# First key unit in three passes, later gate columns, output rows in slots of 30, 16 and 32, weight pieces as two transfers

### What does this kernel compute?

```python
h  = rmsnorm(x) * (1 + scale1(c)) + shift1(c)
pb, pc, ph, q, k, v, z, a, bb, ga, gb = split(h @ w_in)
ya = (pb * dwconv3(pc * ph)) @ w_a_out
q, k, v = silu(conv4(q, k, v));  q, k = l2norm(q), l2norm(k)
g, beta = -exp(a_log) * softplus(a + dt_bias), sigmoid(bb)
o  = rmsnorm(gated_delta_rule(q, k, v, g, beta)) * silu(z)
x  = x + gate1(c) * ((sigmoid(ga) * ya + sigmoid(gb) * (o @ w_b_out)) @ w_o)
h  = rmsnorm(x) * (1 + scale2(c)) + shift2(c)
x  = x + gate2(c) * (relu(h @ w_ff1)**2 @ w_ff2)
y  = rmsnorm(x) * (1 + scale_f(c)) + shift_f(c)
```

### What does the change do?

The gate columns are fetched and copied later and their products made after the first unit. The first unit's products go in three passes over the features: hi weights with hn_hi, lo weights with hn_hi, hi weights with hn_lo. hn_lo moves from GpSimd to VectorE, and the first splits move. The gates' later steps, and the copy of the per-token rows, come one unit later. y is stored as rows 0 to 29, 30 to 45 and 46 to 77. Every ring piece is fetched as two transfers of 64 partitions. The diff, cut to its core:

```diff
-    raw_fills = [16 * raw_place[:i + 1].count(raw_place[i]) for i in range(N_PIECES)]
+    raw_fills = [32 * raw_place[:i + 1].count(raw_place[i]) for i in range(N_PIECES)]
...
+    OUT_ROWS = ((0, 2 * SSTEP - 16), (2 * SSTEP - 16, 2 * SSTEP), (2 * SSTEP, R))
     def rows_out(eng, s, q):
-        r = fresh(s)
-        eng.dma_start(t_out["y"][tokens(s), q * QT:(q + 1) * QT], hn2[SR * q + r.start:SR * q + r.stop, s, :])\
-            .then_inc(S["y_out"], 16)
+        a, b = OUT_ROWS[s]
+        first = SR * q + a - s * SSTEP
+        eng.dma_start(t_out["y"][a:b, q * QT:(q + 1) * QT], hn2[first:first + b - a, s, :]).then_inc(S["y_out"], 16)
...
-            sp.dma_start(raw_piece(i), piece_source(i)).then_inc(raw_full[raw_place[i]], 16)
+            for h in range(2):
+                lanes = slice(64 * h, 64 * h + 64)
+                sp.dma_start(raw_piece(i)[lanes], piece_source(i)[lanes]).then_inc(raw_full[raw_place[i]], 16)
...
     GpSimd
-        with nc.allow_non_contiguous_dma(reason="16 columns"):
-            pool.dma_start(ab_c[:, :, :], by_k(w_in)[:, :, C_AB:C_AB + 16]).then_inc(S["ab_in"], 16)
...
-        for f in range(KT):
-            pool.wait_ge(S["h_hi"], f + 1)
-            pool.tensor_tensor(hn_lo[:, f, :], xT[:, f, :], hn_hi[:, f, :].bitcast(F32), ALU.subtract).then_inc(S["h_split"], 1)
+        pool.wait_ge(S["ada_used"], KT)
+        with nc.allow_non_contiguous_dma(reason="16 columns"):
+            pool.dma_start(ab_c[:, :, :], by_k(w_in)[:, :, C_AB:C_AB + 16]).then_inc(S["ab_in"], 16)
...
     TensorE, first unit
             for k in range(KT):
-                pe.wait_ge(S["h_ready"], k + 1)
-                last = T_.matmul(B2[0:NAB, :], ab_w[:, k, :], xT[:, k, :], start=(k == 0), stop=(k == KT - 1))
...
-                w = piece(pos_of_unit(pr, k // 4))
+                pe.wait_ge(S["hi_done"], k // 4 + 1)
                 pe.wait_ge(S["h_hi"], k + 1)
                 for t in range(2):
-                    exact(pair(u)[:, t, :], [(p[:, k % 4, t * P:(t + 1) * P], hn_hi[:, k, :]) for p in w], k == 0, False)
+                    T_.matmul(pair(u)[:, t, :], parts(k, 0)[:, t * P:(t + 1) * P], hn_hi[:, k, :], start=k == 0, stop=False)
             for k in range(KT):
-                w = piece(pos_of_unit(pr, k // 4))
+                pe.wait_ge(S["lo_done"], k // 4 + 1)
+                for t in range(2):
+                    T_.matmul(pair(u)[:, t, :], parts(k, 1)[:, t * P:(t + 1) * P], hn_hi[:, k, :], start=False, stop=False)
+            for k in range(KT):
                 pe.wait_ge(S["h_split"], k + 1)
...
-            if pr == 6:
+            if pr == 4:
+                gate_rows()
+            elif pr == 7:
                 token_rows()
...
     ScalarE
         act.wait_ge(S["ada_used"], 2 * KT)
+        split(0)
         for f in range(KT):
...
-            if f in (1, 3, 5):
-                split(f // 2)
+            if f in (3, 7):
+                split(f // 4 + 1)
...
     VectorE
             STT(xT[:, f, :], mask[:, :], sh1[:, f:f + 1], xT[:, f, :], ALU.mult, ALU.add).then_inc(S["h_ready"], 1)
-            if f in (3, 5, 7):
-                split((f - 3) // 2)
+        split(0)
+        split(1)
+        for f in range(KT):
+            dve.wait_ge(S["h_hi"], f + 1)
+            TT(hn_lo[:, f, :], xT[:, f, :], hn_hi[:, f, :].bitcast(F32), ALU.subtract).then_inc(S["h_split"], 1)
+        split(2)
```

More of the change, by code:

```diff
@@ L230, in build @@
             "hi_done lo_done w_used",
-            "q_tok q_conv q_squares q_sums cq_done xp_ready conv_done acc_free sq_ready ss_done ab_ready ab_in_sb row_a row_v beta_masked tok_t tok_done",
+            "q_tok q_conv q_squares q_sums cq_done xp_ready ab_w_done conv_done acc_free sq_ready ss_done ab_ready ab_in_sb row_a row_v beta_masked tok_t tok_done",
             "nss_done nln_done nrm_ready dd_done dec_done kbe_done qd_done kkqk_ready at_done nb_done mt_done "
@@ L544, in _ @@
             pool.dma_start(bias[0:H, 1:2], A["a_log"].rearrange("l h -> h l")).then_inc(S["gate_in"], 16)
-        pool.wait_ge(S["ab_in"], 16)
-        pool.tensor_copy(ab_w[:, :, 0:8], ab_c[:, :, 0:8])
-        pool.tensor_copy(ab_w[:, :, 32:40], ab_c[:, :, 8:16]).then_inc(S["pool_ready"], 1)
         for p in range(2):
@@ L571, in _ @@
         pool.memset(bias[:, 6:7], 0.0).then_inc(S["pool_ready"], 1)
-        for f in range(KT):
-            pool.wait_ge(S["h_hi"], f + 1)
-            pool.tensor_tensor(hn_lo[:, f, :], xT[:, f, :], hn_hi[:, f, :].bitcast(F32), ALU.subtract).then_inc(S["h_split"], 1)
+        pool.wait_ge(S["ada_used"], KT)
+        with nc.allow_non_contiguous_dma(reason="16 columns"):
+            pool.dma_start(ab_c[:, :, :], by_k(w_in)[:, :, C_AB:C_AB + 16]).then_inc(S["ab_in"], 16)
+        pool.wait_ge(S["ab_in"], 16)
+        pool.tensor_copy(ab_w[:, :, 0:8], ab_c[:, :, 0:8])
+        pool.tensor_copy(ab_w[:, :, 32:40], ab_c[:, :, 8:16]).then_inc(S["ab_w_done"], 1)
         pool.wait_ge(S["row_a"], 3)
@@ L622, in _ @@
         decays(0)
-        pool.wait_ge(S["h_split"], KT)
+        pool.wait_ge(S["h_ready"], KT)
         pool.tensor_copy(own_h[:, :, :], xT[:, :, W0:NS]).then_inc(S["own_copied"], 1)
@@ L741, in first_unit, with parts @@
             u = f"QKV{pr}"
+            def parts(k, lo):
+                return (hi_at, lo_at)[lo][part_place[k // 4]].rearrange("p (k c) -> p k c", k=4)[:, k % 4, :]
             unit_start(u)
-            pe.wait_ge(S["pool_ready"], 1)
             for k in range(KT):
-                pe.wait_ge(S["h_ready"], k + 1)
-                last = T_.matmul(B2[0:NAB, :], ab_w[:, k, :], xT[:, k, :], start=(k == 0), stop=(k == KT - 1))
-                if k == KT - 1:
-                    last.then_inc(S["ab_ready"], 1)
-                w = piece(pos_of_unit(pr, k // 4))
+                pe.wait_ge(S["hi_done"], k // 4 + 1)
                 pe.wait_ge(S["h_hi"], k + 1)
                 for t in range(2):
-                    exact(pair(u)[:, t, :], [(p[:, k % 4, t * P:(t + 1) * P], hn_hi[:, k, :]) for p in w], k == 0, False)
+                    T_.matmul(pair(u)[:, t, :], parts(k, 0)[:, t * P:(t + 1) * P], hn_hi[:, k, :], start=k == 0, stop=False)
             for k in range(KT):
-                w = piece(pos_of_unit(pr, k // 4))
+                pe.wait_ge(S["lo_done"], k // 4 + 1)
+                for t in range(2):
+                    T_.matmul(pair(u)[:, t, :], parts(k, 1)[:, t * P:(t + 1) * P], hn_hi[:, k, :], start=False, stop=False)
+            for k in range(KT):
                 pe.wait_ge(S["h_split"], k + 1)
                 for t in range(2):
-                    last = T_.matmul(pair(u)[:, t, :], w[0][:, k % 4, t * P:(t + 1) * P], hn_lo[:, k, :], start=False, stop=k == KT - 1)
+                    last = T_.matmul(pair(u)[:, t, :], parts(k, 0)[:, t * P:(t + 1) * P], hn_lo[:, k, :], start=False, stop=k == KT - 1)
                 if k % 4 == 3:
@@ L784, in kv_unit, with gate_rows @@
                 T_.matmul(B1[:, 0:2], ident[:, :], ident[:, 0:2], start=True, stop=True).then_inc(S["ada_part"], 1)
+        def gate_rows():
+            pe.wait_ge(S["ab_w_done"], 1)
+            pe.wait_ge(S["h_ready"], KT)
+            for k in range(KT):
+                last = T_.matmul(B2[0:NAB, :], ab_w[:, k, :], xT[:, k, :], start=(k == 0), stop=(k == KT - 1))
+            last.then_inc(S["ab_ready"], 1)
         def square_sums(n):
@@ L1205, in _ @@
         for pr in KV_UNITS[:-1]:
-            if pr == 4:
+            if pr == 5:
                 gates(0)
-            elif pr == 5:
+            elif pr == 6:
                 gates(1)
@@ L1456, in key_norms @@
             V_.memset(stat[:, 20:21], 0.0).then_inc(S["s_done"], 1)
-            dve.wait_ge(S["pool_ready"], 2)
+            dve.wait_ge(S["pool_ready"], 1)
             decay(0)
@@ L1475, in _ @@
             if pr == 8:
-                key_norms()
-            elif pr == 7:
                 dve.wait_ge(S["tok_t"], 1)
                 V_.tensor_copy(tokv[:, :, :], B2[:, 0:NCH * 12].rearrange("p (c q) -> p c q", q=12)).then_inc(S["tok_done"], 1)
+                key_norms()
         for f in range(2 * KV_UNITS[-2] - 8 + PARTS, N_KV):
```

### What does the profiler show before the change?

One profiled execution on the slowest core, in us unless ns is written; L12 is line 12 of the kernel. 1 busy time (PEld: TensorE's weight loads), 2 busy tenths in 40 slices (PEclk: granted clock), 3 DMA queues, 4 the chain that ended last, 5 costly groups with the idle time before them and its releaser, 6 DMA issues.

```text
span 564.0 us, 16372 instructions; the slowest of 8 cores (552.0 to 564.0 us)
## 1 busy us (share of the span) xinstructions
PE 481.2 (85%) x7461; PEld 322.1 (57%) x7461; DVE 204.4 (36%) x320; ACT 130.9 (23%) x249; POOL 74.8 (13%) x135
## 2 busy tenths in 40 slices
PE   0755998899999797998998699979899969999980
PEld 0512366677777564665666466656566658576650
DVE  0005525634465555475376126512450130000011
ACT  5733234724434021110400011110321121100100
POOL 6404600200000221014103110322000000000000
PEclk9965899799999988898999999989999979999995
DMA  8995248656697799857666855597338969999900
GB/s 213 295 325 176 69 127 263 187 168 195 204 268 237 257 285 340 298 156 210 219 217 162 257 188 151 183 327 218 131 83 287 317 243 300 324 311 335 374 17 23
DMA packets 43523, 126.08 MB, mean 224 GB/s; under 512 B 4341, under 2 KB 15262, under 8 KB 43454
## 3 DMA queue, kind: packets, MB, share of 16 engines
q1 hardware_dynamic: 40324, 120.28, 66.5%
q0 software_dynamic: 1344, 3.64, 3.2%
q10 hardware_dynamic: 1786, 1.11, 0.9%
HBM read 124.09 MB, written 0.92 MB: 222 GB/s over the span
## 4 chain that ended last, share of the span: by engine, by line
PE 72%; DVE 9%; DMA 7%; issue 5%; SPq 3%; ACT 2%; DVEq 0%; ACTq 0%
PE gp L941 27%; PE gp L667 14%; PE dp L941 7%; DMA ada_w<-in_ada_w 4%; PE dp L865 4%; SPq L477 3%; PE dp L874 2%; PE dp L685 2%; PE dp L911 1%; PE dp L876 1%; PE dp L899 1%; PE dp L746 1%; PE dp L924 1%; PE gp L685 1%; DMA raw<-in_ada_w 1%
## 5 line engine op out<-in xcount | busy, mean ns | idle before, releaser
L941 PE MATMUL gp<-raw,own_h 128*32 128x256 f32 x1344 | 93.2, 408 | 5.2 <-issue 5.2
L667 PE MATMUL gp<-hn_hi,w_hi 128*128 128x512 f32 x128 | 55.0, 429 | 7.0 <-DVE w_lo L1371 7.0
L941 PEld LDWEIGHTS gp<-raw,own_h 128*32 128x32 f32 x1344 | 40.8, 115 | 34.7 <-issue 14.4
L667 PE MATMUL gp<-hn_hi,w_lo 128*128 128x512 f32 x128 | 52.0, 406 | 0.0
L667 PE MATMUL gp<-hn_lo,w_hi 128*128 128x512 f32 x112 | 45.3, 404 | 0.0
L941 PE MATMUL gp<-raw,hT 128*32 128x256 f32 x768 | 44.5, 389 | 0.8 <-issue 0.4
L941 PE MATMUL dp<-raw,f 128*32 128x256 f32 x768 | 43.0, 379 | 0.0
L1516 DVE TENSOR_TENSOR mm<-mm,dp 128x256 f32<-128x256 f32 x36 | 13.7, 418 | 80.2 <-PE dp L876 80.2
L941 PEld LDWEIGHTS gp<-raw,hT 128*32 128x32 f32 x768 | 34.4, 113 | 10.1 <-issue 1.8
L667 PEld LDWEIGHTS gp<-hn_hi,w_hi 128*128 128x128 f32 x128 | 25.0, 196 | 25.9 <-DVE w_lo L1371 10.5
L1412 DVE SCALAR_TENSOR_TENSOR acc<-xp,vecs,acc 128x512 f32<-128x512 f32 x48 | 39.1, 814 | 1.7
(11 more groups left out here) (264 smaller groups left out, 647.7 us busy)
## 6 DMA issues: line engine op xcount, KB each, us to landing
raw<-in_w_in SPq DMA_DIRECT2D x72, 512.0 KB, 6.0
raw<-in_w_ff SPq DMA_DIRECT2D x64, 512.0 KB, 10.0
raw<-in_ada_w SPq DMA_DIRECT2D x32, 512.0 KB, 5.6
ada_w<-in_ada_w SPq DMA_DIRECT2D x16, 512.0 KB, 24.0
raw<-in_final_ada_w SPq DMA_DIRECT2D x16, 512.0 KB, 6.8
raw<-in_w_a_out SPq DMA_DIRECT2D x8, 512.0 KB, 5.5
raw<-in_w_b_out SPq DMA_DIRECT2D x8, 512.0 KB, 6.7
raw<-in_w_o SPq DMA_DIRECT2D x8, 512.0 KB, 5.4
```

Of the source, the lines that this page charges most:

```text
L667: last = T_.matmul(out, lhs, rhs, start=start and n == 0, stop=stop and n == len(pairs) - 1)
L941: last = T_.matmul(out[SR * q:SR * q + SR, s, :], lhs[:, s * SSTEP:s * SSTEP + SR], w[:, q * QT:(q + 1) * QT], start=start and s % 2 == 0, ...
```

### What were the times without the change?

| what | before |
|---|---|
| time, median of 3 | 569.0 us (565.0 to 571.15) |
| the profiled execution: time, span of its slowest core | 565.75 us, 564.0 us |
| spans of the 8 cores | 552.0 to 564.0 us |
| TensorE busy | 481.2 us, 85% |
| VectorE, ScalarE, GpSimd busy | 204.4, 130.9, 74.8 us |
| moved | 126.08 MB, mean 224 GB/s |

### What was expected?

TensorE was taken as the bound from about 79 us on, with a slow chain ahead of it from 49 us. 569 us less 9 for the first unit and 6 for the tail gave 554 us, range 546 to 562.

### What happened to the run time?

Change in run time: +6.1%.

The changed kernel takes 603.82 us (median of 4 runs, 601.54 to 611.04) against 570.08 us of the kernel before in the same job: a ratio of 1.061, 95% interval 1.0502 to 1.0718. It is 6% slower. (The TensorE row in the time line of before is miscopied above; the profile has 0755998899999797998998699979899969999980. Nothing rests on it.)

A forecast was written before the change was run, and what follows sets the result against it.

The forecast's parts named there:

- The first unit: TensorE's path at 49 to 79 us: second unit 7 us earlier plus 2 us of shorter stalls, 9 us carried through.
- The step that failed: On every weight transfer: two transfers a piece leave bytes and row sizes alone, so they were given nothing.
- a way to the slower side: Last blocks: half-height transfers move a fifth less, some 20 us back, about 574 us; slower by over 1% had chance 0.04.
- shorter stalls behind w_lo: Second unit: the two stalls, 2.26 and 1.47 us, may shrink as gate products give the ring time; 2 us taken.
- the 72 forecast: Start of TensorE's second unit: near 72 us instead of 78.63, put at 7 us earlier.
- the slow shift adds: VectorE, first unit: 1250 ns a tile from splits between and GpSimd's hn_lo alongside; about 0.65 us without a neighbour.
- The sums of the chain: First unit: eight shift adds at about 0.65 us, two splits at 1.23 us, eight hn_lo at about 0.63 us.
- The stores: Tail after the last hn2: 23-row transfers look serialised on one DMA engine; slots of 30, 16 and 32 end 6 us earlier.

### Why was the prediction wrong?

The prediction was 554 us, from 546 to 562, with 89% on faster; measured were 603.82 us, 6.1% slower than before.

**The step that failed** was to give the two transfers a piece nothing, because bytes and row sizes stay as they are. They do, and so does the number of 4 KB packets; what changes is how long each takes, 159 ns before and 274 after. The main cause of the measured outcome is that every weight transfer writes 64 neighbouring partitions, the lower or the upper half. With one transfer of 128 partitions put back the changed kernel takes 557.91 us, 45.9 us less. With two transfers of the even and the odd partitions it takes 556.34 us, so neither the number of transfers nor their size is it. With the slow lower and upper halves, but the weight rows read in the order of the fast variant, it takes 602.5 us (598.94 and 606.06), so what decides is where SBUF is written, not where HBM is read. And the halves added to the kernel before, alone, take it from 571.91 to 621.55 us.

That all 16 DMA engines crowd into one half at the same time fits this but is not shown. In 480 to 540 us of the changed kernel the 32 completions of a piece's two halves, one for each engine and half, spread over 3.1 us (median), where engines in step would need the 1.1 us of one half at 242 GB/s. Nor is the price fixed: in 560 to 575 us, with the DMA engines full of the same transfers, three of the 8 cores moved 296 to 312 GB/s and the other five 246 to 255. The cause of that is open.

The Trainium skill states a mechanism that fits in "SBUF — State Buffer", section "Door 1: The DMA port swizzle": partitions 0 to 63 reach only 8 of the 16 ports through which DMA writes SBUF, 64 to 127 the other 8, and a transfer to 64 partitions was measured there at 196 GB/s against 328 to 128. The traces here agree in direction: 242 GB/s in a stretch with the DMA engines full, against 317 before. It is not a halving, and 242 lies above the page's 196; here the measurement decides. That it is these ports follows from the page, while the runs show that the choice of partitions decides. The Trainium skill's "DMA: Bandwidth & Descriptors", section "Rules for kernel authors", advises against two transfers to disjoint halves of the partitions because they serialize; here lower and upper halves cost the kernel before 8.9%, even and odd ones cost nothing that the time shows.

**Where the loss arises.** Medians of 8 cores from the traces, the changed kernel against the same with one transfer a piece put back:

| stage | one transfer | two halves | longer by |
|---|---|---|---|
| to the end of the key and value units | 176.6 us | 188.1 us | 11.5 us |
| chunk steps, to the first product of the output weights | 230.0 us | 246.0 us | 16.0 us |
| output products, to the first of the feed-forward | 43.3 us | 48.3 us | 5.0 us |
| feed-forward, to the last hn2 | 93.3 us | 112.6 us | 19.3 us |
| stores | 4.0 us | 4.0 us | 0 |

The rows add up to 51.8 us and not to 45.9, as the traced execution of the changed kernel was its longest, 611.04 us. The halves added to the kernel before, alone, lengthen the same stages by 11.3, 16.6, 8.0 and 17.4 us (traced at 621.62 us against 565.75).

The prediction had named a way to the slower side, half-height transfers that move a fifth less in the last blocks, for 20 us. That much is about what the feed-forward stage lost. What it left out is everything ahead: the ring feeds every stage. In the chunk steps the DMA share rose from 0.69 to 0.85 (medians of 8 cores) and TensorE's gaps grew by some 8 us; the profile names no DMA wait there, so that the weights are behind it follows from the runs, which differ in nothing else. The prediction gave this way far too little weight: it had taken it as a remote chance, where it was the outcome.

**The first unit: mechanism right in the main, gain over-sized.** It was put at 9 us: TensorE's second unit 7 us earlier, and 2 us of shorter stalls behind w_lo. With one transfer a piece put back the second unit starts at 72.8 us (median of 8 cores), close to the 72 forecast, and in part by luck: hn_lo is done at 60.0 us rather than 62, the gate products start at 65.8 us rather than 63.5, and they take 7.1 us rather than 8. But the 78.63 us that the 72 was set against is one core's; the median before is 76.6, so the start gains 3.8 us. The stalls behind w_lo shrink from 2.5 to 1.0 us. At the end of the key and value units the gain is 182.2 - 176.6 = 5.6 us, and it carries through: each stage between there and the last hn2 is within 0.3 us of before. No run had the first unit's change alone; these are stage times of the traces.

The prediction laid the slow shift adds, 1250 ns a tile, to the splits between them and to GpSimd's hn_lo. Only GpSimd lengthens an add, as the kernel before shows:

```profile
48.79 3.75 DVE L1396 SCALAR_TENSOR_TENSOR xT<-mask,sh,xT 128x512 f32<-128x512 f32 x4
50.35 11.09 POOL L575 TENSOR_TENSOR hn_lo<-xT,hn_hi 128x512 fp32r<-128x512 f32 x6 [27.83 <-ACT hn_hi L1143]
54.67 3.43 DVE L1396 SCALAR_TENSOR_TENSOR xT<-mask,sh,xT 128x512 f32<-128x512 f32 x2
60.24 2.41 DVE L1396 SCALAR_TENSOR_TENSOR xT<-mask,sh,xT 128x512 f32<-128x512 f32 x2
```

On core 1 the four adds that run beside hn_lo, from 50.35 us on but for a pause of GpSimd at 61.4 us, take 1.75 us each, the other four 0.75. With hn_lo on VectorE all eight take 0.75 us. The sums of the chain held well: shift adds 5.4 us (5.2 forecast), hn_lo 4.9 (5.0).

**The stores: right, a little under-sized.** The 11 us between the last hn2 and the end of the span before were the eight stores of 23 rows, put down to one busy DMA engine of 16 (share 0.06 at 20 to 22 GB/s). With 30, 16 and 32 rows the time is 4.0 us on all cores, 6.9 us less where 6 were forecast. That is read from the traces; the time of the kernel before with these stores alone, a ratio of 0.9943 (0.9813 to 1.0074), is too uncertain to show it. The Trainium skill explains the long stores in "DMA: Bandwidth & Descriptors", section "Why a DMA increments its semaphore by 16 and not by 1": a transfer is spread over the largest number of engines up to 16 that divides its rows. The traces agree: 23 is a prime number, and a store of 23 rows has one packet that tells of its landing, one of 30 rows has 15.

Without the half-height transfers the sum of 5.6 and 6.9 us is 12.5 us, where 15 were forecast; the ratio of 0.977 (0.9702 to 0.9838) on 571.91 us is 13.2 us, from 9.3 to 17.0.

### What carries over to other kernels?

A transfer's cost isn't its bytes, rows and count alone: look at which partitions each one writes. If a piece must come in two transfers, let each reach over all 128 partitions (here even and odd ones: 556.34 us against 603.82), and give stores row counts that spread over many engines. Read the ns of a packet in the trace: in this kernel, whose weights kept the DMA engines busy for 66.5% of the span, packets that last 1.7 times as long made it 8.9% slower.

### What did the runs show of the hardware?

A 4 KB packet into SBUF has a median of 159 ns when a transfer spans 128 partitions or every second one of them, and 268 to 274 ns when it is confined to 64 neighbouring ones. Two transfers where there was one left no mark on the time: 556.34 against 557.91 us. A store of 23 rows used one DMA engine, one of 30 rows 15, one of 16 or 32 rows 16. A VectorE add of 128x512 took 0.75 us by itself and 1.75 us beside a GpSimd subtraction of the same size. Groupings of partitions other than these two, and the halves issued so that different DMA engines write different halves at one time, were not tried.
